# A decoder trunk on eight cores: three streamed weight loads through GpSimd's queue, in pieces of 2 and 126 rows

## The chip, the cores and the metric

The kernel runs on the 8 cores of one Trainium2 chip, the same program on each, with other tokens. Time is device microseconds of the slowest core. A core has a matrix engine (TensorE, PE in the profile), three engines for elementwise work (VectorE is DVE, ScalarE is ACT, GpSimd is POOL), an engine that mostly issues transfers (SyncE, SP), and 16 DMA engines that move data between the memory of the chip (HBM) and the core's own (SBUF).

## The reference

One layer of a conditioned decoder for a prompt of 512 tokens and 8 samples of 8 tokens, all in float32:

```python
x = x + HALF * gt1 * _swiglu(_rmsnorm(x, g_ffn1) * (1 + sc1) + sh1, w_ffn1_up, w_ffn1_down)
hm = _rmsnorm(x, g_mix) * (1 + scm) + shm
proj = hm @ w_in
...
mix = jnp.concatenate([v, p], axis=-1) @ w_out
x = x + gtm * mix
x = x + HALF * gt2 * _swiglu(_rmsnorm(x, g_ffn2) * (1 + sc2) + sh2, w_ffn2_up, w_ffn2_down)
```

The nine shifts, scales and gates are rows of `silu(c) @ w_ada + b_ada`. Of the mixer's two halves `v` is a gated causal convolution of width 31 with a layer norm behind it, and `p` are trailing means over 2, 4, 8 and 16 tokens, mapped by a matrix for each group. A last RMSNorm gives the output; the last conv and pool inputs are returned as states.

## The kernel before

Each core has 64 prompt tokens, one sample of 8 and 30 tokens of the prompt ahead of its own, 102 at most, and needs all weights for them. The weights are cut into 112 steps of 128 rows by 2048 float32 (1 MB), which stand in HBM in the order of their use, as the tensor `stream`. Steps 0 to 11 are parts of `w_ada` ("ada"), 12 to 42 the first feed-forward block ("up" and "down" steps), 43 to 50 ada again, 51 and 52 the last two downs of that block, 53 to 56 ada, 57 to 62 `w_in`, 63 to 70 ada, 71 to 74 `w_out`, 75 and 76 ada, 77 to 107 the second feed-forward block, 108 and 109 ada, 110 and 111 its last two downs.

SyncE loads the steps in order into `w_raw`, a ring of nine slots (`RAW_SLOTS`): step `i` goes to slot `i % 9`, and from step 9 on its load waits until TensorE has done step `i - 9` (the semaphore `step_done`). Each slot has a semaphore of its own, `raw_ready`, which a landed load raises by 16. The last two steps are loaded in quarters (L345), the other 110 in one piece each (L347).

What happens with a step depends on its kind. An ada step is multiplied as it is (L408; TensorE waits for `raw_ready` itself). Every other step but the last two is split first into two parts, so that float32 products can be made of three faster ones: ScalarE copies it to `w_hi` (L579, `split_hi`, which waits for `raw_ready`), and VectorE writes the remainder over a second view of the same slot, `w_lo` (L765, after `w_hi`). TensorE multiplies `w_hi` by two parts of the tokens (L368, L371) and `w_lo` by one (L376); the last of these raises `step_done`. Both splitters run up to two steps ahead of TensorE (`LEAD`). Each engine's order is fixed by the program.

GpSimd does little: it copies the conv state once it has landed and sends three small results off, `passed_out`, `u_out` (after `u_ready`, at step 60) and `pool_out` (after `pool_tok_ready`, at step 62). Its transfers and SyncE's have different queues in front of the same DMA engines.

Of the kernel before, what the change touches and what calls it, by code (L numbers as in the profile page):

```python
# [22 lines left out]
P = 128  # L23
# [92 lines left out]
RAW_SLOTS = 9  # L116
# [46 lines left out]
X_ROWS = 112  # L163
S_CONV = CHUNKS * HALO
U_KEPT, POOL_KEPT = 48, 32
PASSED = (HALO - DEC_SEQ + POOL_PAD - DEC_SEQ) * BANK
PASSED_ROWS = 16

# [10 lines left out]
def trunk(nc, x_in, stream, vectors, row_vectors, w_pool, conv_state, pool_state, passed_in, consts, y_out, u_out,  # L179
          pool_out, passed_out):  # L180
    ctx = ExitStack()
    with ctx:
        def sb(name, shape, dt=F32):
            return ctx.enter_context(nc.sbuf_tensor(name, shape, dt))

        def sem(name):
            return ctx.enter_context(nc.semaphore(name))
# [4 lines left out]
        w_raw = sb("w_raw", [P, RAW_SLOTS, STEP_N])  # L192
# [54 lines left out]
        conv_state_in, conv_state_ready = sem("conv_state_in"), sem("conv_state_ready")  # L247
        raw_ready = [sem(f"raw_ready{n}") for n in range(RAW_SLOTS)]
        quarter_ready = [[sem(f"quarter_ready{n}_{q}") for q in range(2 * COLS)] for n in range(len(PLAIN))]
        states_sent, y_sent = sem("states_sent"), sem("y_sent")  # L250
        consts_ready, silu_ready, cond_ready, rows_ready = (
            sem("consts_ready"), sem("silu_ready"), sem("cond_ready"), sem("rows_ready"))
        w_hi_ready, w_lo_ready = sem("w_hi_ready"), sem("w_lo_ready")
        step_done, turn_done, acc_first_done = sem("step_done"), sem("turn_done"), sem("acc_first_done")
# [22 lines left out]
        def by_k(w, slot, k):  # L277

            return w[:, slot].rearrange("p (k n) -> p k n", k=k)

        def quarter(n, c, k):

            raw = AT[PLAIN[n]] % RAW_SLOTS
            first = k * D_MODEL + c * BANK
            return w_raw[:, raw, first:first + BANK], slice(first, first + BANK)

        def tile_of(step):

            return main[:, UNIT_NO[step[:-1] + (0,)] % MAIN_TILES]
# [36 lines left out]
        @block.sync  # L326
        def _(sync):
            sync.dma_start(vec[:], vectors).then_inc(vec_in, 16)
            sync.dma_start(rows_raw[:], row_vectors).then_inc(rows_in, 16)
            sync.dma_start(con[:], consts).then_inc(con_in, 16)  # L330
            for i in range(N_STEPS):
                if i == 2:
                    sync.dma_start(x[0:X_ROWS], x_in).then_inc(x_in_sem, 16)
                if i == RAW_SLOTS:
                    sync.dma_start(wp[:], w_pool).then_inc(wp_in, 16)
                    sync.dma_start(conv_state_raw[:], conv_state).then_inc(conv_state_in, 16)
                    sync.dma_start(pool_tok[TOKENS:POOL_TOKENS], pool_state).then_inc(state_in, 16)
                if i >= RAW_SLOTS:
                    sync.wait_ge(step_done, i - RAW_SLOTS + 1)
                if STEPS[i] in PLAIN:  # L340
                    n = PLAIN.index(STEPS[i])
                    for c in range(COLS):
                        for k in range(2):
                            to, of = quarter(n, c, k)
                            sync.dma_start(to, stream[i, :, of]).then_inc(quarter_ready[n][2 * c + k], 16)  # L345
                else:
                    sync.dma_start(w_raw[:, i % RAW_SLOTS], stream[i]).then_inc(raw_ready[i % RAW_SLOTS], 16)  # L347
            for c in range(COLS):
                sync.wait_ge(y_ready[c], 1)
                sync.dma_start(y_out[:, c], hm[0:KEPT, c * BANK:(c + 1) * BANK]).then_inc(y_sent, 16)  # L350
            sync.wait_ge(y_sent, 32)
            sync.wait_ge(states_sent, 48)

        @block.tensor
        def _(pe):
# [26 lines left out]
            def free_tile(step):  # L382
                n = UNIT_NO[step]
                if n >= MAIN_TILES:
                    pe.wait_ge(*tile_released(UNIT_STEPS[n - MAIN_TILES]))
# [6 lines left out]
            def gain_row(n, c):  # L392
                if n + c:
                    pe.wait_ge(g_copied, COLS * n + c)
                row_everywhere(g_ps, ROWS_B + COLS * n + c, True).then_inc(g_done, 1)

            def ada_step(i, s, c, h):

                out = tile_of(STEPS[i])
                if h == 0:  # L400
                    free_tile(STEPS[i])
                    if s in SCALE:
                        gain_row(SCALE.index(s), c)
                raw = i % RAW_SLOTS
                pe.wait_ge(raw_ready[raw], 16 * (i // RAW_SLOTS + 1))
                w = by_k(w_raw, raw, KH)
                for k in range(KH):
                    ins = nc.tensor.matmul(out[STRIP * k:STRIP * (k + 1)], cond[:, KH * h + k], w[:, k],  # L408
                                           start=h == 0, stop=h == 1)
                ins.then_inc(step_done, 1)  # L410
# [35 lines left out]
            def plain_down(n):  # L446

                pe.wait_ge(turn_lo, rest_use(T_HID[1] + PLAIN[n][2]) + 1)
                last = n == len(PLAIN) - 1
                for c in range(COLS):  # L450
                    for k in range(2):
                        pe.wait_ge(quarter_ready[n][2 * c + k], 16)
                        ins = nc.tensor.matmul(acc[0:KEPT, c], hid_whole[:, n, k], quarter(n, c, k)[0], start=False,  # L453
                                               stop=last and k == 1)
                        if last and (c, k) == (0, 1):
                            ins.then_inc(acc_first_done, 1)
                        if not (last and (c, k) == (COLS - 1, 1)):
                            stay_awake(4 * COLS, 1)
                ins.then_inc(step_done, 1)
# [66 lines left out]
            for i, step in enumerate(STEPS):  # L526
                kind = step[0]
                if kind == "ada":
                    ada_step(i, *step[1:])
                elif kind == "up":  # L530
                    wide_step(i, 2 * step[1], step[3])
                elif kind == "in":
                    wide_step(i, 1, step[2])
                elif step in PLAIN:
                    plain_down(PLAIN.index(step))
                elif kind == "down":
                    down_step(i, *step[1:])
                else:
                    out_step(i, step[1])
# [32 lines left out]
        def _(act):  # L572
            def split_hi(i):

                n = SPLIT_NO[i]
                act.wait_ge(raw_ready[i % RAW_SLOTS], 16 * (i // RAW_SLOTS + 1))
                if n >= HI_SLOTS:
                    act.wait_ge(step_done, SPLIT_STEPS[n - HI_SLOTS] + 1)
                nc.scalar.activation(w_hi[:, n % HI_SLOTS], w_raw[:, i % RAW_SLOTS], ACT.Copy).then_inc(w_hi_ready, 1)  # L579
# [3 lines left out]
            def split_to(end):  # L583

                for i in range(steps_split[0], min(end, N_STEPS)):
                    if is_split(i):
                        split_hi(i)
                    steps_split[0] = i + 1
# [81 lines left out]
            for i, step in enumerate(STEPS):  # L670
# [4 lines left out]
                if kind == "ada":  # L675
                    _, s, c, h = step
                    if s in SCALE and h == 0:
                        copy_gain(SCALE.index(s), c)
                    if (s, c, h) == (SHIFT[0], 1, 0):
                        root(0)  # L680
                    if h == 1:
                        hi_cond_rows(i, s, c)
# [67 lines left out]
        def _(dve):  # L750
# [138 lines left out]
            for i, step in enumerate(STEPS):  # L889
# [6 lines left out]
                if kind == "ada":  # L896
                    _, s, c, h = step
                    if h == 1:
                        lo_cond_rows(i, s, c)
# [66 lines left out]

        @block.gpsimd
        def _(pool):
            pool.wait_ge(conv_state_in, 16)
            nc.gpsimd.tensor_copy(conv_ext[:, :, CONV_P:CONV_P + HALO],  # L970
                                  conv_state_raw[:].rearrange("p (c t) -> p c t", c=CHUNKS)).then_inc(conv_state_ready, 1)
            pool.dma_start(passed_out, passed_in).then_inc(states_sent, 16)
            pool.wait_ge(u_ready, 1)
            pool.dma_start(u_out, u_tok[KEPT - U_KEPT:KEPT]).then_inc(states_sent, 16)
            pool.wait_ge(pool_tok_ready, 1)
            pool.dma_start(pool_out, pool_tok[KEPT - POOL_KEPT:KEPT]).then_inc(states_sent, 16)


def rows_by_chunk(a):
# [117 lines left out]
```

## Time and profile before

| | us |
|---|---|
| runs of the kernel: median of 2 (lowest, highest) | 377.74 (376.39, 379.09) |
| the profiled execution, its own time | 377.82 |
| its span on the slowest core (core 1) | 376.0 |
| spans of all eight cores | 370.2 to 376.0 |

| engine | busy us | share of the span | instructions |
|---|---|---|---|
| PE, matrix products | 314.3 | 84% | 1379 |
| DVE | 243.9 | 65% | 207 |
| ACT | 202.6 | 54% | 222 |
| POOL | 2.1 | 1% | 8 |

The core moved 119.67 MB, a mean of 318 GB/s. The chain of work that ended last is 47% PE, 31% DMA, 10% DVE and 7% ACT. A busy share is an average over stages with different limits; the chain of waits says in which stretch which engine was waited for. "DMA to landing" is the time from the issue of a transfer to the moment when the last of its 16 DMA engines has reported. SPq L347 is SyncE's issue of a load.

### The profile page before, as it was taken

Reading aid. Unit: us, or ns where it says so; the run is one execution under the profiler, and the core shown is the slowest. Engines: PE = TensorE matmul, PEld = TensorE weight load, DVE = VectorE, ACT = ScalarE, POOL = GpSimd, SP = SyncE. Lnnn points to the kernel's source line nnn. Section 1 sums busy time; section 2 is a strip of 40 time slices with the busy share of each in tenths; the row PEclk is TensorE's granted clock in tenths of the full one; section 3 lists DMA queues with packets and bytes.
Section 4 is the critical chain, followed back from the end, with each engine's and each line's share of the span. In section 5 each row is a group of like instructions: output and inputs, shape, how many; then the busy total and the mean of one; then the engine's idle time right before and its main releaser. Section 6 shows DMA issues by size and latency. Waiting matters only on the chain.

```text
span 376.0 us, 3673 instructions; the slowest of 8 cores (370.2 to 376.0 us)
## 1 busy us (share of the span) xinstructions
PE 314.3 (84%) x1379; PEld 173.1 (46%) x1379; DVE 243.9 (65%) x207; ACT 202.6 (54%) x222; POOL 2.1 (1%) x8
## 2 busy tenths in 40 slices
PE   0468639999999999684979896699899999999992
PEld 0011217666556666212447551354555555555540
DVE  2002527987777778213747989768869887888714
ACT  1063246677666576123457433693777666667523
POOL 0000000000000000000000000000000000000000
PEclk9996879999999999867889899779999999999997
DMA  7999999999999999999999999999999999999900
GB/s 193 328 342 325 335 342 342 349 345 310 336 339 338 342 342 346 341 341 331 337 340 339 343 334 343 339 345 338 339 343 336 330 346 342 338 341 340 285 29 31
DMA packets 18167, 119.67 MB, mean 318 GB/s; under 512 B 2199, under 2 KB 2327, under 8 KB 4070
## 3 DMA queue, kind: packets, MB, share of 16 engines
q1 hardware_dynamic: 18038, 119.22, 94.2%
q8 instruction: 11, 0.18, 0.2%
q0 software_dynamic: 112, 0.22, 0.2%
q14 instruction: 6, 0.05, 0.0%
HBM read 118.97 MB, written 0.52 MB: 318 GB/s over the span
## 4 chain that ended last, share of the span: by engine, by line
PE 47%; DMA 31%; DVE 10%; ACT 7%; issue 3%; SPq 1%; ACTq 0%; DVEq 0%
DMA w_raw<-stream 31%; PE main L376 10%; PE main L368 8%; PE main L371 8%; ACT w_hi L579 6%; DVE w_lo L765 5%; PE acc L368 4%; PE acc L371 4%; PE acc L376 4%; PE acc L453 2%; PE g_ps L389 2%; PE main L408 2%; DVE taps L865 1%; DVE scaled L851 1%; DVE cond_rows L782 1%
## 5 line engine op out<-in xcount | busy, mean ns | idle before, releaser
L765 DVE TENSOR_TENSOR w_lo<-w_raw,w_hi 128x2048 fp32r<-128x2048 f32 x74 | 167.5, 2290 | 54.8 <-ACT w_hi L579 54.7
L579 ACT ACTIVATE w_hi<-w_raw 128x2048 fp32r<-128x2048 f32 x74 | 139.2, 1912 | 34.1 <-DMA w_raw<-stream 32.6
L368 PE MATMUL main<-w_hi,hm_hi 128*102 128x512 f32 (+1 forms) x200 | 81.0, 405 | 7.9 <-ACT w_hi L579 6.3
L371 PE MATMUL main<-w_hi,hm_lo 128*102 128x512 f32 (+1 forms) x200 | 80.0, 400 | 0.0
L408 PE MATMUL main<-w_raw,cond 128*32 128x512 f32 x288 | 46.9, 742 | 25.6 <-DMA w_raw<-stream 25.3
L376 PE MATMUL main<-w_lo,hm_hi 128*102 128x512 f32 (+1 forms) x200 | 56.2, 402 | 2.2 <-DVE w_lo L765 1.6
L368 PEld LDWEIGHTS main<-w_hi,hm_hi 128*102 128x102 f32 (+1 forms) x200 | 31.8, 159 | 26.6 <-issue 10.1
L782 DVE SCALAR_TENSOR_TENSOR cond_rows<-main,con,cond_hi 128x512 fp32r<-128x512 f32 x18 | 13.5, 749 | 43.7 <-ACT cond_hi L652 43.7
L376 PEld LDWEIGHTS main<-w_lo,hm_hi 128*102 128x102 f32 (+1 forms) x200 | 29.2, 156 | 25.5 <-DVE w_lo L765 14.1
L371 PEld LDWEIGHTS main<-w_hi,hm_lo 128*102 128x102 f32 (+1 forms) x200 | 32.0, 160 | 14.2
L652 ACT ACTIVATE cond_hi<-main 128x512 fp32r<-128x512 f32 x18 | 10.6, 591 | 42.0 <-PE main L408 42.0
L368 PE MATMUL acc<-w_hi,hid_hi 128*102 128x512 f32 (+1 forms) x80 | 26.7, 416 | 4.4 <-ACT w_hi L579 4.4
L639 ACT ACTIVATE sil<-main 102x256 f32<-102x256 f32 (+1 forms) x22 | 8.5, 384 | 37.5 <-PE main L376 37.5
L408 PEld LDWEIGHTS main<-w_raw,cond 128*32 128x32 f32 x288 | 6.8, 118 | 44.2 <-issue 23.8
L371 PE MATMUL acc<-w_hi,hid_lo 128*102 128x512 f32 (+1 forms) x80 | 25.8, 404 | 0.0
L376 PE MATMUL acc<-w_lo,hid_hi 128*102 128x512 f32 (+1 forms) x80 | 22.8, 407 | 0.3
L662 ACT ACTIVATE mod<-main 102x512 f32<-102x512 f32 x12 | 7.2, 596 | 26.2 <-PE main L421 26.2
L389 PE MATMUL g_ps<-rows_split,onehot 128*102 128x512 f32 x43 | 18.9, 537 | 0.3 <-ACT g_rows L645 0.3
L389 PE MATMUL main<-rows_split,onehot 128*102 128x512 f32 x18 | 9.4, 522 | 8.5 <-DVE cond_rows L782 8.5
L376 PEld LDWEIGHTS acc<-w_lo,hid_hi 128*102 128x102 f32 (+1 forms) x80 | 12.4, 161 | 8.2 <-DVE w_lo L765 2.7
L371 PEld LDWEIGHTS acc<-w_hi,hid_lo 128*102 128x102 f32 (+1 forms) x80 | 12.9, 161 | 6.4
L368 PEld LDWEIGHTS acc<-w_hi,hid_hi 128*102 128x102 f32 (+1 forms) x80 | 11.5, 161 | 8.7 <-issue 5.3
(89 smaller groups left out, 207.6 us busy)
## 6 DMA issues: line engine op xcount, KB each, us to landing
w_raw<-stream SPq DMA_DIRECT2D x110, 1024.0 KB, 21.7
w_raw<-stream SPq DMA_DIRECT2D x8, 256.0 KB, 16.0
x<-x_in SPq DMA_DIRECT2D x1, 448.0 KB, 12.5
con<-consts SPq DMA_DIRECT2D x1, 310.5 KB, 5.1
y_out<-hm SPq DMA_DIRECT2D x2, 144.0 KB
rows_raw<-row_vectors SPq DMA_DIRECT2D x1, 256.0 KB, 4.2
wp<-w_pool SPq DMA_DIRECT2D x1, 256.0 KB, 29.0
u_out<-u_tok POOLq DMA_DIRECT2D x1, 96.0 KB, 6.0
```

Source lines behind the costliest of these rows:

```text
L368: nc.tensor.matmul(out[c], x_hi[kk], hi[:, kk, cols], start=start and kk == 0, stop=False)
L371: nc.tensor.matmul(out[c], x_lo[kk], hi[:, kk, cols], start=False, stop=False)
L376: ins = nc.tensor.matmul(out[c], x_hi[kk], lo[:, kk, cols], start=False, stop=stop and kk == k - 1)
L389: return nc.tensor.matmul(out[0:TOKENS], onehot[:, row:row + 1].broadcast_to([P, TOKENS]), rows_split[:], start=True, stop=stop)
L408: ins = nc.tensor.matmul(out[STRIP * k:STRIP * (k + 1)], cond[:, KH * h + k], w[:, k], start=h == 0, stop=h == 1)
L453: ins = nc.tensor.matmul(acc[0:KEPT, c], hid_whole[:, n, k], quarter(n, c, k)[0], start=False, stop=last and k == 1)
L579: nc.scalar.activation(w_hi[:, n % HI_SLOTS], w_raw[:, i % RAW_SLOTS], ACT.Copy).then_inc(w_hi_ready, 1)
L639: nc.scalar.activation(sil[0:m, n % 2], tile_of(STEPS[i])[0:m, 0:HID], ACT.Silu).then_inc(sil_ready, 1)
L652: nc.scalar.activation(cond_hi[:], tile_of(STEPS[i]), ACT.Copy).then_inc(cond_rows_hi, 1)
L662: nc.scalar.activation(mod_row(s)[0:TOKENS, c * BANK:(c + 1) * BANK], tile_of(("ada", s, c, 0))[0:TOKENS], ACT.Copy, scale=1.0 if s in SHI ...
L765: nc.vector.tensor_tensor(w_lo[:, i % RAW_SLOTS], w_raw[:, i % RAW_SLOTS], w_hi[:, n % HI_SLOTS].bitcast(F32), ALU.subtract).then_inc(w_lo ...
L782: nc.vector.scalar_tensor_tensor(cond_rows[:, u % 2], tile_of(STEPS[i]), con[:, C_REST:C_REST + 1], cond_hi[:].bitcast(F32), ALU.mult, ALU ...
```

## The change

The loads of steps 30, 55 and 80 are taken out of SyncE's list and issued by GpSimd, each as two transfers, rows 0 and 1 of the step and then rows 2 to 127. They wait for the same slot as before. Both transfers raise a semaphore of the step's own, so whoever reads the step (ScalarE for 30 and 80, TensorE for the ada step 55) waits for 32 on that; the counts for later steps in the same slot are lowered by one load. The loads of 30 and 55 stand in GpSimd's queue between `passed_out` and `u_out`, that of 80 behind `pool_out`.

```diff
+RELIEVED, RELIEF_ROWS = (30, 55, 80), 2
...
+        def loaded(i):
+
+            if i in RELIEVED:
+                return relieved_ready[RELIEVED.index(i)], 32
+            same_slot = [r for r in RELIEVED if r < i and r % RAW_SLOTS == i % RAW_SLOTS]
+            return raw_ready[i % RAW_SLOTS], 16 * (i // RAW_SLOTS + 1 - len(same_slot))
...
+                if i in RELIEVED:
+                    continue
                 if i >= RAW_SLOTS:
                     sync.wait_ge(step_done, i - RAW_SLOTS + 1)
...
-                pe.wait_ge(raw_ready[raw], 16 * (i // RAW_SLOTS + 1))
+                pe.wait_ge(*loaded(i))
...
-                act.wait_ge(raw_ready[i % RAW_SLOTS], 16 * (i // RAW_SLOTS + 1))
+                act.wait_ge(*loaded(i))
...
         def _(pool):
+            def load_relieved(i):
+
+                pool.wait_ge(step_done, i - RAW_SLOTS + 1)
+                for rows in (slice(0, RELIEF_ROWS), slice(RELIEF_ROWS, P)):
+                    pool.dma_start(w_raw[rows, i % RAW_SLOTS], stream[i, rows]).then_inc(
+                        relieved_ready[RELIEVED.index(i)], 16)
+
...
             pool.dma_start(passed_out, passed_in).then_inc(states_sent, 16)
+            load_relieved(RELIEVED[0])
+            load_relieved(RELIEVED[1])
             pool.wait_ge(u_ready, 1)
...
             pool.dma_start(pool_out, pool_tok[KEPT - POOL_KEPT:KEPT]).then_inc(states_sent, 16)
+            load_relieved(RELIEVED[2])
```

GpSimd's queue before, from the copy of the conv state to the end of the program:

```order
L970 COPY conv_ext<-conv_state_raw 128x4x30 [waits conv_state_in]
L972 DMA passed_out<-passed_in 16x928
L974 DMA u_out<-u_tok 48x512 [waits u_ready]
L976 DMA pool_out<-pool_tok 32x512 [waits pool_tok_ready]
L182 UNCONDITIONAL_BRANCH
```

The same stretch of GpSimd's queue now:

```order
L988 COPY conv_ext<-conv_state_raw 128x4x30 [waits conv_state_in]
L990 DMA passed_out<-passed_in 16x928
L984 DMA w_raw<-stream 2x2048 [waits step_done]
L984 DMA w_raw<-stream 126x2048
L984 DMA w_raw<-stream 2x2048 [waits step_done]
L984 DMA w_raw<-stream 126x2048
L994 DMA u_out<-u_tok 48x512 [waits u_ready]
L996 DMA pool_out<-pool_tok 32x512 [waits pool_tok_ready]
L984 DMA w_raw<-stream 2x2048 [waits step_done]
L984 DMA w_raw<-stream 126x2048
```

Six transfers were added, two for each of the three steps; u_out and pool_out now stand behind those of steps 30 and 55.

SyncE's queue before, its loads from step 9 on (a row stands for all that read alike; x is their count):

```order
L337 DMA pool_tok<-pool_state 15x512
L347 DMA w_raw<-stream 128x2048 [waits step_done] x101
L345 DMA w_raw<-stream 128x512 [waits step_done]
L345 DMA w_raw<-stream 128x512 x3
L345 DMA w_raw<-stream 128x512 [waits step_done]
L345 DMA w_raw<-stream 128x512 x3
```

And now:

```order
L346 DMA pool_tok<-pool_state 15x512
L358 DMA w_raw<-stream 128x2048 [waits step_done] x98
L356 DMA w_raw<-stream 128x512 [waits step_done]
L356 DMA w_raw<-stream 128x512 x3
L356 DMA w_raw<-stream 128x512 [waits step_done]
L356 DMA w_raw<-stream 128x512 x3
```

Three of the 101 loads that wait for a slot are gone; the order of the others is unchanged. No other engine's order changes.

## Rows read from the trace of the kernel before

**Rows 1.** Page, part 2: DMA busy in tenths, 40 slices of 9.4 us

```profile
DMA  7999999999999999999999999999999999999900
```

**Rows 2.** Page, part 3: DMA queue, packets, MB, share of 16 engines' span

```profile
q1 hardware_dynamic: 18038, 119.22, 94.2%
q8 instruction: 11, 0.18, 0.2%
q0 software_dynamic: 112, 0.22, 0.2%
```

**Rows 3.** Chain of waits, shares by line, 5 to 174.3 and 174.3 to 376

```profile
by line: DMA w_raw<-stream 68.1%; PE main L376 6.8%; ACT w_hi L579 5.6%; PE main L368 5.6%; PE main L371 5.4%; DVE w_lo L765 4.1%; PE acc L376 1.9%; PE acc L368 1.1%; PE acc L371 1.1%; issue 0.4%; SPq L347 0.3%; PE turn L495 0.3%; ACT hid_h
...
by line: PE main L376 13.0%; PE main L368 10.9%; PE main L371 10.7%; ACT w_hi L579 6.6%; PE acc L368 6.4%; PE acc L371 6.3%; issue 5.8%; PE acc L376 5.6%; DVE w_lo L765 5.2%; PE acc L453 3.5%; PE g_ps L389 3.2%; PE main L408 2.9%; DVE taps 
```

**Rows 4.** Chain in order of time, 80 to 190: start us, us, what

```profile
85.94 22.67 DMA w_raw<-stream
...
117.01 23.45 DMA w_raw<-stream
...
152.04 22.22 DMA w_raw<-stream
...
174.28 1.92 ACT w_hi L579
```

**Rows 5.** Line L347, the load issued at 332.3

```profile
L347 SPq DMA_DIRECT2D w_raw<-stream x1: 328/328/328, 332.3 to 332.3; - x1
...
DMA to landing us min/median/max: 18.0/18.0/18.0
```

**Rows 6.** Timeline of ACT, 346 to 352: start us, us, instruction

```profile
347.20 5.52 ACT L579 ACTIVATE w_hi<-w_raw 128x2048 fp32r<-128x2048 f32 x3
```

**Rows 7.** Stretches: us, engines' busy us (x), PEclk, DMA share, GB/s

```profile
354.00:356.00 2.00, 2.00 (x12) 1.27 (x11) 1.98 (x2) 0.38 (x1) 0.00 (x0) 1.00 0.93 310
356.00:358.00 2.00, 2.00 (x11) 1.20 (x9) 0.50 (x2) 0.00 (x0) 0.00 (x0) 1.00 0.56 206
358.00:360.00 2.00, 2.00 (x20) 0.62 (x18) 0.31 (x1) 0.00 (x0) 0.00 (x0) 1.00 0.18 69
360.00:362.00 2.00, 2.00 (x10) 0.82 (x6) 0.75 (x1) 0.60 (x1) 0.00 (x0) 1.00 0.04 15
```

**Rows 8.** DMA queues, 0 to 174

```profile
q8 instruction: 5, 0.08, 0.2%
```

**Rows 9.** Timeline of POOL, 30 to 376

```profile
38.23 0.63 POOL L972 DMA_DIRECT2D passed_out<-passed_in  x1
...
220.66 0.50 POOL L976 DMA_DIRECT2D pool_out<-pool_tok  x1 [8.44 <-ACT pool_tok L708]
```

**Rows 10.** DMA issues: engine xcount, KB each, median us to landing

```profile
w_raw<-stream SPq DMA_DIRECT2D x110, 1024.0 KB, 21.7
...
u_out<-u_tok POOLq DMA_DIRECT2D x1, 96.0 KB, 6.0
...
passed_out<-passed_in POOLq DMA_DIRECT2D x1, 58.0 KB, 6.6
```

**Rows 11.** DMA queues, 42.2 to 44.6

```profile
q0 software_dynamic: 32, 0.06, 9.8%
```

**Rows 12.** Waits, 108.6 to 152: us in total, times, longest us

```profile
ACT w_hi L579 <- DMA w_raw<-stream: 12.1, 10, 1.4
```

**Rows 13.** Chain in order of time, 338 to 376

```profile
342.82 1.14 PE main L376 x4
...
351.50 1.14 PE main L376 x4
```

**Rows 14.** Line L347, the load issued at 161.1

```profile
L347 SPq DMA_DIRECT2D w_raw<-stream x1: 328/328/328, 161.1 to 161.1; - x1
...
DMA to landing us min/median/max: 25.5/25.5/25.5
```

More of the change, by code:

```diff
@@ L249, in trunk @@
         quarter_ready = [[sem(f"quarter_ready{n}_{q}") for q in range(2 * COLS)] for n in range(len(PLAIN))]
+        relieved_ready = [sem(f"relieved_ready{n}") for n in range(len(RELIEVED))]
         states_sent, y_sent = sem("states_sent"), sem("y_sent")
```

## The prediction

> **What bounds the kernel now.** I read the slices of the page first. The DMA engines are busy in every slice from the second to the 38th [rows 1]: the weight stream never pauses before 350 us. The hardware queue, which carries that stream, took 94.2% of sixteen engines' span for 119.22 MB [rows 2]. So one row of 8192 bytes costs an engine 0.942 x 16 x 376.0 / (119.22 / 0.008192) = 0.389 us, and one step (128 rows, eight to an engine) 3.1 us.
>
> Then the chain of waits, in two halves. Up to 174.3 us the stream is 68.1% of it; after 174.3 no transfer is among its larger lines [rows 3]. In order of time the first half reads: a load issued at 85.94 lands after 22.67 us, ScalarE splits it at once, TensorE works, a slot comes free, and the load issued at 117.01 is awaited for 23.45 us, then the one issued at 152.04 for 22.22 us [rows 4]. By the program's count these are the loads of steps 30, 40 and 51; the ten steps from the first to the second take 31.07 us, 3.1 a step, which is the stream's own pace. Step 51 lands at 174.26, and ScalarE starts on it at 174.28 [rows 4]. From there to the end the chain is compute. So **the end moves with the landing of step 51**, as long as the later steps don't land too late in their turn. How near that is: the load of step 107, issued at 332.3, lands 18.0 us later, at 350.3, and ScalarE gets to it as the third of three splits that take 5.52 us from 347.20, at 350.9 [rows 5, 6]: 0.6 us to spare.
>
> A step has landed when the slowest of its 16 engines has. That they are uneven is seen where the stream ends: the busy shares of the stretches from 354 on are 0.93, 0.56, 0.18 and 0.04 [rows 7], in sum 3.42 us of sixteen engines, so evenly shared work would have ended at 357.4. In 358 to 360 there is work for 0.18 x 2 x 16 = 5.8 us of single engines, and in 360 to 362 for 1.3 us: two or three engines run on by some 3 us, the last of them past 360. A cause is at hand: 11 instruction packets, 0.2% of the engines' span, some 12 us of one engine's time [rows 2]. Spread over 16 engines that would be 0.8 us each and unseen; on two it is 6 us each, which the tail fits when it is allowed for that a late engine catches up once the others are idle. Five of the packets fall before 174 us [rows 8], 0.2% of 16 x 174 us = 5.6 us. I take two lagging engines, 2.8 us behind at step 51; the bounds are 0.35 us (spread over 16) and 5.6 (all on one).
>
> **The change, part by part.** SP loses 3 of its 118 stream issues and their waits: nothing, since the loads behind them wait for slots of their own. GpSimd gains six DMA issues. Its queue is in order: the load of step 80 stands behind u_out and pool_out, and pool_out is issued at 220.66 [rows 9], long before step 71 is done; u_out stands behind the load of step 55, whose slot is free by 161. Neither is held up. The other readers wait for 32 on a semaphore of their own: nothing.
>
> *Shares.* No row shows how 2 and 126 rows fall on 16 engines. So far GpSimd's queue moved 112 packets, seven for each engine [rows 2], in transfers of 16, 48 and 32 rows, which 16 divides. For 126 the ends are: nine rows on each of fourteen engines and one row on each of the other two, or about eight on all. I take the first, as equal shares are what the known transfers have. Then each changed step saves two engines 7 x 0.389 = 2.7 us and costs fourteen engines 0.39 us. Whether the two are the lagging ones no row tells; I take it that they are, as both numbers are two.
>
> *Overtaking.* The stream's loads land a median of 21.7 us after their issue, GpSimd's small ones after 6.0 and 6.6 us [rows 10], though they share the engines: GpSimd's queue does not stand behind what SP has queued. A changed step therefore jumps ahead of most of the 22.67 / 3.1 = 7 steps that wait, and everything queued before it lands later. GpSimd issued passed_out at 38.23, and all its 32 packets lie in the stretch from 42.2 on [rows 9, 11]: 4 us to the first packet.
>
> *Step 30* (slot free at 85.94). Steps 25 to 29 land later, on fourteen engines by nine rows, 3.5 us, less the up to 2.8 us by which these led the slow ones: 0.7 to 3.5 us. That is hidden before step 51: ScalarE waited 12.1 us for landings between 108.6 and 152 [rows 12], and TensorE can do three steps in 8.68 us (342.82 to 351.50 [rows 13]), 2.9 each against 3.1 for the stream, 4 us won back over the 21 steps to 51. Without this cover it would cost those 0.7 to 3.5 us. What lasts is the relief: against a last engine 2.8 us behind, the slow two are now at +0.1 and the rest at +0.4. Step 51 would land 2.4 us earlier.
>
> *Step 55* (slot free at 161.1, when its old load is issued, to land 25.5 us later [rows 14]). With 4 us to the first packet it starts at 165. If the two queues take turns by rows, nine of its rows and nine of SP's take 18 x 0.389 = 7.0 us, to 172. That lies ahead of step 51's landing, so step 51 comes later on fourteen engines by all nine rows: 0.4 + 3.5 = +3.9 us, against the +2.8 of before. **Step 51 lands 1.1 us later**, and there is no cover: ScalarE waits for it. If GpSimd's packets are of half a row, its nine rows take 10.5 us, and all but one row are still ahead.
>
> *Step 80.* Its jump delays steps 77 to 79, in the half where the chain holds no transfer. What it leaves is the third relief: 21 rows, 8.2 us, off two engines, and 1.2 us on fourteen. At the end the last engine's lag of 2.6 to 4.6 us (it stops in the stretch from 360 to 362, against 357.4) becomes 1.2: 1.4 to 3.4 us more to spare on top of the 0.6 of step 107, so the stream doesn't take over there.
>
> Sum: 377.8 us for the profiled execution (0.1 above the median of the runs) - 2.4 + 3.5 = **378.9 us**.
>
> **Rivals.**
> 1. *The relief carries.* If step 55's rows start after 172 or are served slowly, step 51 is not delayed and its 2.4 us stay: 375.4. The end allows it in most of the 2.0 to 4.0 us to spare there. For it: nothing shows how long GpSimd takes over 126 rows. Against: passed_out needed 4 us to its first packet, and from 161.1 to step 51's landing at 174.26 there are 13.
> 2. *The relief falls beside the lagging engines,* or the rows go out about eight to an engine. Then the slow engines keep their 2.8 us and step 55 puts eight or nine rows (3.1 to 3.5 us) ahead of step 51 on them too: 381.1 to 381.7, say 381.3. For it: no row names an engine. Against: 16 doesn't divide 126.
>    The Trainium skill, "DMA: Bandwidth & Descriptors", section "Why a DMA increments its semaphore by 16 and not by 1", has both: a transfer runs on the largest number of engines up to 16 that divides its rows (2 on two, 126 on fourteen), but some direct copies issued from GpSimd go out on 16 with the rows rounded up. By the first the sum is the forecast's, by the second this rival's; no run here shows it yet. The same page's section "Latency and other measured facts" calls engines 7 and 15 usually the slower ones; by that too this rival would hold.
> 3. *GpSimd's loads land late* (the other side). Its 58 KB took 2.6 us beyond the 4 to the first packet. At that price 1024 KB would take 46 us and land 50 us after the issue. The point that decides is 22.7 us for step 30 (what the chain allows it now) and 25.5 for step 55; at 50 us step 30 alone costs 27 us, about 405. At the price of u_out (96 KB in 2 us beyond the 4) it is 25.3 us: 2.6 us late at step 30, 380.4. Against the worst: SP's stream moves 1024 KB in 3.1 us on the same engines, and half of that pace is 6.2.
>
> **How the numbers follow.** Forecast 0.45 (own range 377.5 to 380.3), rival 1 0.25, rival 2 0.20, rival 3 0.08 (0.05 of it beyond 385), 0.02 for the rest. The range takes in rival 1 at 375.4 and rival 2 at 381.7 with a little beside: 375.0 to 382.0. A measurement of this kernel tells about 2% from no change, 7.5 us, and the first three cases lie inside: same 0.93, slower 0.05, faster 0.02.
>
> **What would show it.** Right: the loads of steps 30, 55 and 80 land about 10 to 12 us after their issue; ScalarE's split of step 51 starts near 175.4; the busy shares after 358 shrink. Rival 1: that split near 172. Rival 2: it is near 177 and the tail after 358 stays. Rival 3: the chain names a wait for step 30 that is over 22.7 us long. Wrong altogether: the chain's second half begins to name the stream, or two other engines trail at the end.

## The result, and the profile after

The changed kernel takes 383.0 us (median of 11 runs, 382.15 to 384.03), against 378.33 for the kernel before (10 runs). The ratio is 1.0129, 95% interval 1.0107 to 1.0151. By the medians it is 4.7 us slower, under 2% but well clear of the noise. The forecast was 378.9 with a range to 382.0; the time lies outside it, on the far side of rival 2 (381.3). The profiled execution took 382.42 us, its slowest core (core 3) 380.6, 4.6 more than in the kernel before.

Page of the changed kernel, part 2 (40 slices of 9.5 us) and the queues of part 3:

```profile
DMA  7999999999999999999999999999999999999800
GB/s 188 331 338 321 336 344 342 353 331 303 330 330 346 338 345 347 348 290 341 327 342 347 345 338 342 343 344 262 360 333 348 347 341 344 342 351 338 246 1 31
DMA packets 18263, 119.67 MB, mean 314 GB/s; under 512 B 2295, under 2 KB 2423, under 8 KB 4166
q1 hardware_dynamic: 17606, 116.07, 90.3%
q0 software_dynamic: 640, 3.37, 3.6%
```

The DMA engines are as busy as in [rows 1], but the rate has three dents (a dent is a stretch in which the core's transfers bring fewer bytes per us): 303, 290 and 262 GB/s, 8, 16 and 26% under the mean of the slices on either side. They stand where the three steps are loaded through GpSimd (slices 10, 18 and 28). So the engines were busy with packets that took longer. GpSimd's queue has 640 packets, 528 more than in [rows 2], which is 176 for each changed step: 128 rows and 48 others.

Its DMA issues (engine xcount, KB each, median us to landing):

```profile
w_raw<-stream POOLq DMA_DIRECT2D x3, 1008.0 KB, 14.3
w_raw<-stream POOLq DMA_DIRECT2D x3, 16.0 KB, 6.8
```

The large pieces land 14.3 us after their issue, where 10 to 12 were expected; none is near the 22.7 and 25.5 us at which the chain would have waited for it [rows 4, 14].

Its chain of waits in order of time (start us, us, what), core 3:

```profile
74.25 26.54 DMA w_raw<-stream
100.81 1.92 ACT w_hi L590
...
154.26 24.81 DMA w_raw<-stream
179.09 1.92 ACT w_hi L590
```

The last wait of the chain for the stream is still step 51, as in [rows 4], and ScalarE starts on it at 179.09 instead of 174.28. From there to the end the slowest core needs 380.6 - 179.09 = 201.5 us; before it was 376.0 - 174.28 = 201.7. All of the 4.6 us has been lost by the landing of step 51, and what lies behind it has not changed.

Stretches around the load of step 55 (us, engines' busy us (x), PEclk, DMA share, GB/s), before on core 1, and after on core 3, where GpSimd issued that load at 160.94:

```profile
165.00:170.00 5.00, 4.46 (x21) 0.79 (x19) 0.84 (x2) 2.17 (x4) 0.00 (x0) 0.77 1.01 347
170.00:175.00 5.00, 1.06 (x8) 0.16 (x8) 0.60 (x1) 0.72 (x1) 0.00 (x0) 0.92 0.95 318
175.00:180.00 5.00, 3.66 (x9) 2.62 (x10) 3.34 (x3) 4.00 (x4) 0.00 (x0) 0.50 1.01 336
```

```profile
165.00:170.00 5.00, 1.47 (x9) 0.32 (x9) 0.75 (x1) 1.36 (x3) 0.00 (x0) 0.82 0.99 265
170.00:175.00 5.00, 2.71 (x10) 0.62 (x10) 0.00 (x0) 0.00 (x0) 0.00 (x0) 0.50 1.03 244
175.00:180.00 5.00, 2.27 (x9) 0.20 (x8) 0.69 (x1) 0.91 (x1) 0.00 (x0) 0.50 1.00 408
```

With the engines full in both, the ten microseconds from 165 bring 2.55 MB instead of 3.33: 0.78 MB less, 2.3 us of the stream at 333 GB/s. The five after them bring more than usual, 408, and give about 1 us of it back.

DMA queues in the same place, 165.1 to 174.4, core 3 of the changed kernel (packets, MB, share of 16 engines):

```profile
DMA packets 340, 2.32 MB, mean 249 GB/s; under 512 B 57, under 2 KB 57, under 8 KB 57
q1 hardware_dynamic: 176, 1.28, 54.0%
q0 software_dynamic: 164, 1.04, 46.1%
```

The two queues share the engines about evenly, as the prediction took it. But 8 KB, one row with its share of the small packets, cost an engine 0.461 x 16 x 9.3 / (1.04 / 0.008192) = 0.54 us in GpSimd's queue, and by the same sum 0.51 in SyncE's. The prediction used 0.389 for both.

The tail of the stream after (core 3), to set beside [rows 7]:

```profile
358.00:360.00 2.00, 2.00 (x12) 1.26 (x11) 2.00 (x2) 0.00 (x0) 0.00 (x0) 1.00 0.91 348
360.00:362.00 2.00, 2.00 (x12) 1.27 (x11) 1.10 (x3) 0.38 (x1) 0.00 (x0) 1.00 0.19 65
362.00:364.00 2.00, 2.00 (x18) 0.98 (x20) 0.31 (x1) 0.00 (x0) 0.00 (x0) 1.00 0.00 1
```

The stream ends some 2.5 us later. On this core its end is shorter than that of core 1 in [rows 7], but the ends differ from core to core. By the prediction's own measure, how long after the end of evenly shared work the last engine stops, read from stretches of 0.25 us, the eight cores have 1.9 to 3.9 us, on average 2.6; before they had 1.5 to 3.8, on average 2.7. Engines that run on by themselves are still there, and no relief is to be seen.

### The profile page after: what moved, and what is told of

Same layout as the page of the kernel before. It is cut to its first block, busy times and chain, and to the rows that moved or that the text cites. A ratio compares the mean times of both kernels' runs of the same rounds, so it can differ in the third digit from the quotient of the medians.

```text
span 380.6 us, 3676 instructions; the slowest of 8 cores (376.5 to 380.6 us)
## 1 busy us (share of the span) xinstructions
PE 312.0 (82%) x1379; PEld 175.7 (46%) x1379; DVE 243.2 (64%) x207; ACT 200.4 (53%) x222; POOL 5.2 (1%) x14
## 2 busy tenths in 40 slices
DMA packets 18263, 119.67 MB, mean 314 GB/s; under 512 B 2295, under 2 KB 2423, under 8 KB 4166
## 4 chain that ended last, share of the span: by engine, by line
PE 55%; DMA 25%; DVE 8%; ACT 6%; issue 4%; SPq 1%; ACTq 0%; DVEq 0%
DMA w_raw<-stream 25%; PE main L387 12%; PE main L379 10%; PE main L382 10%; ACT w_hi L590 5%; PE acc L379 5%; PE acc L382 5%; PE acc L387 4%; DVE w_lo L776 3%; PE main L419 2%; PE acc L464 2%; PE g_ps L400 2%; DVE taps L876 1%; DVE scaled L862 1%; PE main L400 1%
## 5 line engine op out<-in xcount | busy, mean ns | idle before, releaser
L590 ACT ACTIVATE w_hi<-w_raw 128x2048 fp32r<-128x2048 f32 x74 | 137.8, 1912 | 27.8 <-DMA w_raw<-stream 27.8
L379 PE MATMUL main<-w_hi,hm_hi 128*102 128x512 f32 (+1 forms) x200 | 82.0, 410 | 10.2 <-ACT w_hi L590 8.6
L382 PE MATMUL main<-w_hi,hm_lo 128*102 128x512 f32 (+1 forms) x200 | 81.2, 406 | 0.0
L419 PE MATMUL main<-w_raw,cond 128*32 128x512 f32 x288 | 44.9, 716 | 32.5 <-DMA w_raw<-stream 32.5
L387 PE MATMUL main<-w_lo,hm_hi 128*102 128x512 f32 (+1 forms) x200 | 57.6, 411 | 1.2 <-DVE w_lo L776 0.7
L387 PEld LDWEIGHTS main<-w_lo,hm_hi 128*102 128x102 f32 (+1 forms) x200 | 30.8, 162 | 23.7 <-DVE w_lo L776 10.9
## 6 DMA issues: line engine op xcount, KB each, us to landing
w_raw<-stream POOLq DMA_DIRECT2D x3, 1008.0 KB, 14.3
```

The costliest lines, as they stand in the source:

```text
L379: nc.tensor.matmul(out[c], x_hi[kk], hi[:, kk, cols], start=start and kk == 0, stop=False)
L382: nc.tensor.matmul(out[c], x_lo[kk], hi[:, kk, cols], start=False, stop=False)
L387: ins = nc.tensor.matmul(out[c], x_hi[kk], lo[:, kk, cols], start=False, stop=stop and kk == k - 1)
```

## The experiments

Two theories were on the table after this. **Rows about eight to an engine, and slow pieces** (mine after the result): nothing is relieved, step 55's rows go ahead of step 51's, and a piece of 126 rows slows both queues while it moves. **GpSimd's queue itself** (the rival): this queue, or its descriptors (the entries that tell the DMA engines what to move), or two transfers for a step, slow the stream whatever the rows are.

The table gives for every run the ratio to the kernel before (in brackets the median of the executions that enter it), how much later ScalarE starts on step 51 (mean over the eight cores' timelines, 173.2 us before), and the us from that start to the end in the slowest core (201.7 before). The last two columns come from one profile of each kernel.

| run | ratio, 95% interval | step 51 | to the end |
|---|---|---|---|
| the change | 1.0129, 1.0107 to 1.0151 (383.0) | +5.5 | 201.5 |
| step 30 alone | 1.0089, 1.0059 to 1.0119 (382.3) | +2.2 | 205.3 |
| step 55 alone | 1.0098, 1.0064 to 1.0131 (383.2) | +5.6 | 201.5 |
| step 80 alone | 1.0055, 1.0032 to 1.0079 (380.5) | +0.1 | 203.5 |
| three steps, whole | 1.0064, 1.0043 to 1.0085 (381.6) | +3.3 | 201.1 |
| steps 30 and 80, whole | 1.0014, 0.9991 to 1.0037 (379.7) | +1.7 | 201.5 |
| step 55 whole, ScalarE's queue | 1.0090, 1.0056 to 1.0124 (382.3) | +3.9 | 201.8 |
| pieces 2 + 126, SyncE's queue | 1.0166, 1.0118 to 1.0214 (384.6) | +1.7 | 204.0 |
| halves, 64 neighbouring rows | 1.0233, 1.0154 to 1.0311 (388.1) | +6.8 | 204.0 |
| halves, every second row | 1.0072, 1.0046 to 1.0098 (381.6) | +4.8 | 201.6 |
| halves, of the columns | 1.0169, 1.0144 to 1.0194 (385.4) | +7.1 | 201.2 |
| step 51 alone, whole | 0.9983, 0.9967 to 1.0000 (378.4) | -2.6 | 203.3 |

In two of them, step 30 alone and the halves of neighbouring rows, the slowest core of the profile had a lower mean granted clock (0.873 and 0.865, where most cores have 0.92 to 0.95), so their last column is not the load's doing. Such cores were in every execution of step 30 alone, so its ratio is no price of the load and decides nothing between the times expected for it. They were in all but one of the halves: that one took 384.7 us, 1.5% over the 378.8 of the kernel before.

### One step at a time

```diff
-RELIEVED, RELIEF_ROWS = (30, 55, 80), 2
+RELIEVED, RELIEF_ROWS = (30,), 2
```

and the same with `(55,)` and `(80,)`; the calls for the other steps are taken out of GpSimd's program.

Step 30:

> Only step 30 goes through GpSimd. Theory A (it matters which awaited step is overtaken, and step 55's load overtakes step 51): steps 25 to 29 land late but the delay is made up before step 51, so 378 to 379 us against 378.3 before. Theory B (each GpSimd load costs the stream a fixed loss of bandwidth, wherever it stands): a third of the +4.7 us, 379.9.

Step 55:

> Only step 55 goes through GpSimd. Theory A: nearly all of the loss, 381.5 to 383 us; ScalarE's split of step 51 starts 4 to 6 us later than the 174.3 of before. Theory B: a third, 379.9.

Step 80:

> Only step 80 goes through GpSimd. Theory A: the second half of the chain holds no transfer, 378 to 379. Theory B: a third, 379.9. If the cores that end on the stream feel the loss of bandwidth, up to 380.

Step 55 alone delays step 51 as much as the whole change (+5.6 and +5.5), within the 4 to 6 us that were expected. It is the step that sets the change's time. Its chain and stretches (core 7):

```profile
151.84 28.06 DMA w_raw<-stream
179.93 1.92 ACT w_hi L590
```

```profile
165.00:170.00 5.00, 1.39 (x9) 0.24 (x9) 0.75 (x1) 1.09 (x2) 0.00 (x0) 0.91 1.04 275
170.00:175.00 5.00, 3.04 (x10) 0.62 (x10) 0.23 (x1) 0.00 (x0) 0.00 (x0) 0.50 0.97 261
175.00:180.00 5.00, 1.94 (x8) 0.20 (x8) 0.46 (x1) 0.07 (x1) 0.00 (x0) 0.50 1.03 423
```

Step 30 alone was to bring 2.4 us by relief; step 51 lands 2.2 us later instead. The cover that the prediction named against a late step 30 (ScalarE's slack, TensorE faster than the stream) is no help where the stream itself has lost time, not a reader of it. From 10 to 172 us a core's transfers moved 0.42 MB less than before (mean of the eight), 1.3 us at 333 GB/s; where the other 0.9 us come from is not shown. The same count gives 0.68 MB for step 55 alone and 0.86 for the change. The delays do not add up: 2.2 and 5.6 us stand against 5.5 in the change, and no run shows why.

Step 80 alone shows how its jump can be felt, which the prediction put at nothing: 380.5 us, just above the highest of the expected cases. Its chain (core 4) waits once more in the second half:

```profile
234.53 31.26 DMA w_raw<-stream
265.85 1.79 issue
267.64 0.40 ACT hm_hi L634
```

The load issued at 234.53 lands at 265.8. ScalarE splits that step in the 1.79 us called issue here, and only then comes, in its fixed order, to the modulated tokens (`hm_hi`) of the second feed-forward block; the way from step 51 to the end is 1.8 us longer (203.5). Seven of the eight cores have such a wait on their chain, of 30.4 to 31.5 us. In the change none has it: there the readers come some 5 us later, as step 51 does, and the late landing is hidden.

### Whole steps through GpSimd

```diff
-                for rows in (slice(0, RELIEF_ROWS), slice(RELIEF_ROWS, P)):
+                for rows in (slice(0, P),):
```

with 16 instead of 32 to wait for.

> All three steps through GpSimd, but each in one piece of 128 rows, eight to an engine. If the pieces of 2 and 126 rows relieve no engine (rival 2 of the prediction), it costs the same as the change, 382.5 to 383.5. If the pieces do relieve two lagging engines, this is 2 to 3 us slower than the change, 385 to 386. If two transfers for one step are what costs, it is near 379.

Then the same without step 55:

> Steps 30 and 80 through GpSimd in one piece of 128 rows each, step 55 left to SyncE. If jumping ahead of step 51 is what whole steps cost (381.6 with all three): step 51 lands within 0.7 us of before, time 378.0 to 379.3, no different from before. If every load through GpSimd costs some 1 us whichever step it is: 380 to 381. If taking rows off SyncE's queue relieved a late engine: step 51 over 1 us earlier than before, under 377.5.

Whole steps, core 0: the page's packets, the issue, the chain, and the same stretches as above:

```profile
DMA packets 18167, 119.67 MB, mean 316 GB/s; under 512 B 2199, under 2 KB 2327, under 8 KB 4070
q0 software_dynamic: 544, 3.37, 2.6%
w_raw<-stream POOLq DMA_DIRECT2D x3, 1024.0 KB, 11.6
```

```profile
151.35 25.88 DMA w_raw<-stream
177.26 1.92 ACT w_hi L590
```

```profile
165.00:170.00 5.00, 1.60 (x17) 0.32 (x9) 0.75 (x1) 1.47 (x3) 0.00 (x0) 1.00 1.01 324
170.00:175.00 5.00, 2.32 (x16) 0.46 (x10) 0.69 (x1) 0.00 (x0) 0.00 (x0) 0.57 0.98 349
```

No dent: 324 and 349 GB/s while the step moves through the second queue. So that queue by itself costs the engines nothing, and the rival falls but for two transfers to a step, which are tried further below. What is left is the overtaking: step 51 lands 3.3 us later, near the 3.1 us of a step at full rate that the prediction worked with. The time, 381.6, lies between the cases that were expected. Without step 55 no change can be told (1.0014), though step 51 is 1.7 us later in the one profile, more than the 0.7 that was expected. Some 0.7 us of that are no effect of the loads, as 0.24 MB less had been moved by 84 us, before the first of them was issued; the rest is open. By the times, the overtaking of step 51 is what whole steps pay for.

The packets settle where the rows went. A whole step takes (544 - 112) / 3 = 144: 128 rows and 16 reports. The change's two pieces take 176: 128 rows, 2 x 16 reports, and 16 more, all of them under 512 bytes (2295 against 2199, that is 96, of which 48 are the second reports). Sixteen is what fills 2 rows up to 16 and 126 up to 128. So by their packets both pieces went out on sixteen engines, the second about eight rows to each. The Trainium skill, "DMA: Bandwidth & Descriptors", section "Why a DMA increments its semaphore by 16 and not by 1", has this as its exception for some direct copies issued from GpSimd; these 640 packets agree with it, and not with the rule to which it is the exception.

### Step 55 through ScalarE's queue

```diff
+                    if i == RELIEVED[0] - RAW_SLOTS:
+                        act.wait_ge(step_done, i + 1)
+                        nc.scalar.dma_start(w_raw[:, RELIEVED[0] % RAW_SLOTS], stream[RELIEVED[0]]).then_inc(
+                            relieved_ready[0], 16)
```

> Step 55 alone, whole, issued by ScalarE at the moment when its slot is free. It overtakes steps 49 to 54 as through GpSimd, but with SyncE's kind of queue and no piece of 126 rows. Overtaking theory: step 51 lands 3 us later than before, 380.5 to 381.5. Theory that only pieces or GpSimd's descriptors cost: 378 to 379.

The queues of this kernel (core 7), 165 to 171:

```profile
q10 hardware_dynamic: 127, 1.04, 52.8%
q1 hardware_dynamic: 140, 1.01, 49.1%
```

A hardware queue of another engine overtakes just as well: the two share the engines evenly, at 0.528 x 16 x 6 / (1.04 / 0.008192) = 0.40 us for a row, and step 51 lands 3.9 us later. The delay belongs to a second queue as such. The time, 382.3, is a little above the 380.5 to 381.5 of the overtaking theory.

### The same pieces on SyncE's own queue

```diff
-                if i in RELIEVED:
-                    continue
+                elif i in RELIEVED:
+                    for rows in (slice(0, RELIEF_ROWS), slice(RELIEF_ROWS, P)):
+                        sync.dma_start(w_raw[rows, i % RAW_SLOTS], stream[i, rows]).then_inc(
+                            relieved_ready[RELIEVED.index(i)], 16)
```

> The three steps go back to SyncE's queue, in their old places, but in pieces of 2 and 126 rows. Nothing is overtaken. Theory S (the piece of 126 rows is what slows the stream, whoever issues it; in the change the rate fell from about 340 to 262 GB/s while such a piece moved): the rate falls here too and the stream loses about 1 us for each of the three, 380 to 381 us against 378.4. Theory G (GpSimd's own descriptors slow the stream): no fall of the rate, 378 to 379. If SyncE puts 126 rows on fourteen engines, nine each, there is also a lag on these.

Its queue on the page (core 6):

```profile
q1 hardware_dynamic: 18038, 119.22, 94.2%
```

The same queue in the dent behind step 51, from 181 to 190, then the stretches there and at the tail:

```profile
q1 hardware_dynamic: 274, 2.01, 101.5%
```

```profile
180.00:185.00 5.00, 4.85 (x14) 3.45 (x15) 4.92 (x3) 3.89 (x5) 0.00 (x0) 0.61 1.02 254
185.00:190.00 5.00, 4.07 (x22) 2.08 (x20) 3.29 (x6) 0.80 (x3) 0.00 (x0) 1.00 1.01 218
190.00:195.00 5.00, 1.07 (x8) 0.16 (x8) 3.76 (x7) 1.83 (x5) 0.00 (x0) 0.91 0.99 354
```

```profile
364.00:366.00 2.00, 2.00 (x21) 0.79 (x19) 0.31 (x1) 0.00 (x0) 0.00 (x0) 1.00 0.21 78
366.00:368.00 2.00, 2.00 (x12) 0.66 (x5) 0.75 (x1) 0.60 (x1) 0.00 (x0) 1.00 0.07 26
```

Without any overtaking and without GpSimd the dent is there, and deeper: 254 and 218 GB/s, and by the sum used above 0.60 us for 8 KB. The pieces make it, not the queue. And here the packets fit the rows as the prediction dealt them: they are the 18038 of [rows 2], although three steps are loaded in two transfers each, so a step still has 144, 128 rows and 16 reports, which is what two reports for the piece of 2 rows and fourteen for that of 126 make. No gain shows beside the dent: the stream ends later, and by the measure used above the last engine is 3.6 us behind (mean of eight cores; 2.7 before). With 384.6 us this kernel is well above the 380 to 381 that were expected. Its ratio is also above the change's, but the intervals overlap.

### What makes a piece slow

Three ways of halving the three steps, all through GpSimd's queue with six transfers: rows 0 to 63 and 64 to 127; even rows and odd rows; columns 0 to 1023 and 1024 to 2047 of all rows.

```diff
-RELIEVED, RELIEF_ROWS = (30, 55, 80), 2
+RELIEVED, RELIEF_ROWS = (30, 55, 80), 64
```

> As the change, but in pieces of 64 and 64 rows, which 16 divides. If it is that 126 can't be divided by 16 that slows the stream, the rate stays near 335 GB/s while they move, as with whole steps, and the time is theirs, about 380.8. If any piece short of 128 rows is slow, for the way its rows are dealt to the engines, the rate falls as with 126 rows and the time is that of the change, 382.5 to 383.5.

```diff
-                for rows in (slice(0, RELIEF_ROWS), slice(RELIEF_ROWS, P)):
+                for rows in (slice(0, P, 2), slice(1, P, 2)):
```

> As the halves of 64 rows through GpSimd's queue, but each piece has every second row (even rows, then odd ones), so that it is spread over all 128 partitions of SBUF instead of 64 neighbours. If the halves were slow because each lies in one half of the partitions: the rate stays above 310 GB/s while these pieces move and step 51 lands 3 to 4 us later than before, 381 to 382.5. If any piece short of a whole step is slow, wherever its rows lie: 235 to 270 GB/s, step 51 some 6 to 7 us later, 385 to 389.

```diff
+                for cols in (slice(0, 1024), slice(1024, 2048)):
+                    pool.dma_start(w_raw[:, i % RAW_SLOTS, cols], stream[i, :, cols]).then_inc(
```

> As the change, but each of the three steps goes through GpSimd's queue as two pieces of all 128 rows by half of the columns (4 KB packets, six transfers as in the change). If a piece of fewer than 128 rows is what slows the stream: the rate stays at 320 to 350 GB/s while the pieces move, step 51 lands 3 to 4 us later than before and what is left of it at step 57 is under 0.7 us, time 380.5 to 382 as with whole steps (381.6). If two transfers for a step through the second queue, or its descriptors, slow it: 250 to 280 GB/s while they move, step 51 5.5 us later, over 1.5 us left at step 57, 383 or more. If the forecast's taking of turns by rows holds with half rows: step 51 up to 3.1 us more than with whole steps.

Queues while step 55 moves: neighbouring rows (core 2, 170.3 to 180.9), every second row (core 1, 164.9 to 171.0), columns (core 6, 167.1 to 179.5):

```profile
DMA packets 393, 2.77 MB, mean 261 GB/s; under 512 B 56, under 2 KB 56, under 8 KB 56
q1 hardware_dynamic: 233, 1.70, 60.1%
q0 software_dynamic: 159, 1.05, 39.4%
```

```profile
DMA packets 282, 2.04 MB, mean 334 GB/s; under 512 B 33, under 2 KB 33, under 8 KB 33
q0 software_dynamic: 142, 1.03, 49.2%
q1 hardware_dynamic: 140, 1.01, 48.7%
```

```profile
DMA packets 622, 3.50 MB, mean 282 GB/s; under 512 B 68, under 2 KB 68, under 8 KB 324
q1 hardware_dynamic: 335, 2.43, 65.8%
q0 software_dynamic: 286, 1.05, 32.0%
```

By the same sum, 8 KB in GpSimd's queue cost an engine 0.52 us with neighbouring rows, 0.38 with every second row, and 0.50 in two packets of 4 KB with columns; in SyncE's queue 0.49, 0.39 and 0.44. All eight cores agree: in the stretches of 5 us in which step 55 moves, the lowest rate of a core is 233 to 254 GB/s with neighbouring rows and 324 to 347 with every second row. Two pieces of 64 rows each are slow when they fill one half of SBUF's partitions (the 128 lanes of that memory, one for each row of a step), and the stream keeps the rate it has with a whole step when they are spread over all. So it is neither the second transfer nor the count of rows that slows, but **which rows a piece takes**. These settle two things at once, the partitions that it goes to and the places in HBM that it comes from, and no run moves one without the other; that it is the partitions is argued, not shown. The time with every second row, 381.6, is that of whole steps; step 51 is later than there (4.8 us against 3.3, where 3 to 4 were expected), and 0.7 us of its delay stand, as above, ahead of the first load. My expectation that any piece short of 128 rows is slow, which the halves of neighbouring rows had seemed to bear out, fell with the even and odd rows. Columns, which reach all partitions, were to keep 320 to 350 GB/s if only short pieces are slow, and moved at 282: they have a price of their own, with twice the packets, each at more than half the time, and with packet taken by packet more of SyncE's rows go between them, so the step needs 12 us.

The Trainium skill, "SBUF — State Buffer", section "Door 1: The DMA port swizzle (why `[64,N]` ≈ `[32,N]`)", says that the rate of a transfer depends on how many of the ports its partitions reach, and that 64 neighbouring ones reach half as many as 128. The two kinds of halves agree with it (261 and 334 GB/s). By that rule alone 126 neighbouring rows would reach as many ports as a whole step and keep the rate; measured are 249. The same skill, "DMA: Bandwidth & Descriptors", section "The descriptor swizzle", says of a transfer to 128 partitions that each engine writes one port of its own. That would set a whole step apart from 126 rows, but no run here shows which engine wrote which partition, so for the 126 rows the last step of the cause stays open.

### Step 51 through GpSimd

If a step that overtakes delays those that wait, the awaited step could do the overtaking.

```diff
-RELIEVED, RELIEF_ROWS = (30, 55, 80), 2
+RELIEVED, RELIEF_ROWS = (51,), 2
```

loaded whole.

> Step 51 itself, the awaited one, goes through GpSimd in one piece of 128 rows, and overtakes the ada steps 45 to 50, which need no split. Overtaking theory: its splits are done while step 50 lands, and TensorE goes on at once: 0 to 2 us faster than before, 376.5 to 378.4. If every load through GpSimd costs, whichever it is, 379 to 380.5.

That first run gave no ratio; its profile had ScalarE start on step 51 2.5 us earlier (mean of eight cores). It was repeated:

> Step 51 alone through GpSimd in one piece, as once before, when too few undisturbed runs were left for a verdict. It jumps ahead of the steps that wait: ScalarE's split of step 51 starts some 2 us earlier, that of step 52 0 to 1.5 us later than before. If the end moves with the landing of step 51: 375.5 to 376.5. If it moves with the later of steps 51 and 52: 378 to 379.

ScalarE's splits of steps 51 and 52 in the repeat (core 3), and its chain:

```profile
171.56 1.90 ACT L590 ACTIVATE w_hi<-w_raw 128x2048 fp32r<-128x2048 f32 x1
178.14 1.91 ACT L590 ACTIVATE w_hi<-w_raw 128x2048 fp32r<-128x2048 f32 x1 [1.52 <-DMA w_raw<-stream]
```

```profile
152.93 25.20 DMA w_raw<-stream
178.14 1.92 ACT w_hi L590
```

Step 51 comes 2.6 us earlier, and the chain now waits for step 52, which lands 0.6 us later than before (mean of eight cores). The time is at the edge of no change (0.9983, 0.9967 to 1.0000); against the 378.3 on which the expectation was built that is 377.7, between its two cases. Most of what step 51 gains is lost again to the wait for step 52; no version tried beats the kernel before by more than this.

## Why the prediction failed, point by point

- **What bounds the kernel: held,** with its condition that later steps are not too late in their turn. The end moved with the start on step 51: 201.1 to 201.8 us from there to the end in the slowest core, in the kernel before, the change and six of the experiments, for starts from 174.3 to 182.3 (in their other cores 197.2 to 201.8). Where a later step was late, it was 203.3 to 204.0: step 80 alone, step 51 alone, the pieces on SyncE's queue. The run with step 51 alone adds that little is won by drawing it earlier by itself, as step 52 lands right behind it.
- ***Shares*: failed.** "Nine rows on each of fourteen engines and one row on each of the other two" was taken for GpSimd's queue, and 2.7 us of relief for each step with it. The packets fit both pieces on sixteen engines, and the last engine's lag at the end is what it was (2.6 us, 2.7 before). The evidence that I took (known transfers had equal shares) came from transfers that 16 divides, which could not tell the two ends apart; both ends should have had about the same chance. By the packets the nine-row deal does occur, on SyncE's queue, where no gain shows. Whether two engines lag, and which, no run shows; that term of the relief stays as unproven as it was.
- ***Step 30*, -2.4 us: failed** with it. At step 51 the forecast missed by 4.4 us, and these 2.4 of relief are the larger part. Alone it makes step 51 2.2 us later, 1.3 of them by bytes that had not been moved.
- ***Step 55*, +3.5 us: right mechanism, mis-sized.** Alone and whole it gives +3.9 us (ScalarE's queue), and the three steps whole give +3.3 (GpSimd), near the 3.1 that eight rows at 0.389 us make. Alone with 126 rows it is +5.6. The 1.7 to 2.3 us between are about the size of the dent, 2.3 us for 0.78 MB of missing stream, of which some is given back later. This is the rest of the miss. That a piece could slow the rows beside it was in no term of the sum: the price of a row came from whole steps alone [rows 2], and I carried it over to another shape.
- ***Step 80*, nothing: hidden in the change, wrong by itself.** Alone it costs 0.55%, by a wait in the second half, which had no transfer among the chain's larger lines [rows 3].
- **Overtaking, and turns by packets: held.** 176 and 164 packets of the two queues lie in the same 9.3 us.
- **The sum**, in the forecast's terms: +5.5 us at step 51 instead of +1.1, and 383.0 instead of 378.9. Rival 2 had the deal of the rows and the tail right, and ended 1.7 us short for want of the dent; its own terms on 377.8 begin at 380.9, not 381.1, which changes nothing here. Rivals 1 and 3 did not happen: step 51 is not earlier, and the loads landed in time.

## What to carry to other kernels

A load that jumps a full queue makes the waiting loads later by about its own length, here 3.3 to 3.9 us for one of 3.1; find the one that is awaited next without slack, and don't jump ahead of that. When a tile's load is split, take every second row for each piece, or leave it whole: here, in pieces of neighbouring rows the same bytes cost some 40% more of the DMA engines' time, on SyncE's queue over 50%, and in halves of the columns some 30%. And a price taken from transfers of one shape is no price for another: give the new shape a range of its own.

## What was not expected of the hardware

- Pieces of 126 or 64 neighbouring rows lower the core's rate from some 335 to between 218 and 275 GB/s with all DMA engines busy, and they slow the other queue's packets about as much as their own (0.51 and 0.54 us instead of 0.389). Why 126 rows do so is open.
- After such a piece the rate is above the usual for some 5 us, 408 and 423 GB/s. No run shows why.
- Every second row of a step, in two transfers, moves at the rate of the whole step in one: 334 GB/s, where the whole step has 324 and 349.
- By their packet counts, GpSimd's queue puts a piece of 2 rows on sixteen engines, with small packets in place of the rows that are missing, and SyncE's puts it on two.
